# A hybrid two-block network on one core: the recurrence's three lanes shifted by 8 rounds each, four attention heads moved to the end of the mixer

### What is the reference?

```python
def dilated_attention(q, k, v, rel_bias_table):          # 12 heads of 64
    for window, dilation in ((128, 1), (512, 4), (2048, 16)):
        o, lse = dilated_pattern(q, k, v, rel_bias_table, window, dilation)
        ...
    weights = softmax(stack(lses), axis=0)
    return sum(weights[..., None] * stack(outs), axis=0)

def rwkv7_scan(r, decay, k, v, kk, a):                   # 12 heads of 64, 256 steps
    def step(state, inp):
        r_t, w_t, k_t, v_t, kk_t, a_t = inp
        sa = einsum('bhvk,bhk->bhv', state, -kk_t)
        state = (state * w_t[:, :, None, :] + sa[..., None] * (kk_t * a_t)[:, :, None, :]
                 + v_t[..., None] * k_t[:, :, None, :])
        return state, einsum('bhvk,bhk->bhv', state, r_t)
...
    y = rwkv7_scan(r, decay, k, v, kk, a)
    mean = mean(y, axis=-1)
    y = (y - mean) * rsqrt(mean((y - mean)**2) + RWKV_GN_EPS)
    y = y * ln_gain + ln_bias
    y = y + sum(r * k * r_k, axis=-1, keepdims=True) * v
    return y.reshape(b, s, C_WIDTH) * g
...
    oa = rmsnorm(dilated_attention(...), attn_out_gain)
    return concatenate([oa, ob, oc], axis=-1) @ w_out
```

### What does the change do?

Lane i of the recurrence begins with 8*i empty rounds, so its two jobs run from round 0, 8 or 16. Of the twelve attention heads the first eight stay at the beginning of the two side lanes; then come empty rounds, the finishing of the first three recurrence jobs, and the last four heads with the attention norm behind them. The gain and bias rows of the group norm (LNG, LNB) are put where other heads' q and k lay, and their loads wait for heads 6 and 7 instead of 10 and 11. No arithmetic is changed.

```diff
--- before.py
+++ after.py
@@ -951,7 +951,7 @@
         LORA = 0
         MASKS, PAIR = 6144, 7426
         GUP, YT, LE = 4096, 6144, (5632, 7680)
-        LNG, LNB = 0, C_W
+        LNG, LNB = Z_QK, Z_QK + 6 * S
         gup = rw(GUP, 2, C_W)
         yt = rw(YT, TB, C_W)
         level0_t = sp_(MASKS + 7 * P, P)
@@ -1384,21 +1384,41 @@
                            mean=col(2 * TB), var=col(2 * TB))
                       for i, (m, at) in enumerate(((sp_, 3328), (ar, 21248)))]
         DILATED = ((0, P), (P, S))
-        side_jobs = []
-        for n in range(A_H):
+        side_jobs, finishes = [], []
+
+        def head_job(n):
             j = Steps(head_lanes[n % 2]["chain"], pe="scores turned mixed", act="exp0 exp1 copied",
                       dve="max0 max1 neg recip put0 put1")
             j.kind, j.h, j.lane = "head", n, head_lanes[n % 2]
             side_jobs.append(j)
-        a_norm = Steps(head_lanes[1]["chain"], act="sq", pool="rstd", dve="sq1 mean x0 x1")
-        a_norm.kind, a_norm.lane, a_norm.ssq, a_norm.rstd = "norm", head_lanes[1], col(2), col(2)
-        finishes = []
-        for b in range(3):
+
+        def finish_job(b):
             lane = head_lanes[b % 2]
             j = Steps(lane["chain"], pe="fgate", act="fsq", dve=FIN_DVE, pool=FIN_POOL)
             j.kind, j.lane, j.made = "finish", lane, rk_jobs[b]
             finishes.append(j)
-        LANE_JOBS = [side_jobs[0::2] + [finishes[0], finishes[2]], side_jobs[1::2] + [a_norm, finishes[1]]]
+
+        HEADS_FIRST = 8
+        for n in range(HEADS_FIRST):
+            head_job(n)
+        for b in range(3):
+            finish_job(b)
+        for n in range(HEADS_FIRST, A_H):
+            head_job(n)
+        a_norm = Steps(head_lanes[1]["chain"], act="sq", pool="rstd", dve="sq1 mean x0 x1")
+        a_norm.kind, a_norm.lane, a_norm.ssq, a_norm.rstd = "norm", head_lanes[1], col(2), col(2)
+
+        class Pause:
+            kind = "pause"
+
+            def __init__(self, rounds):
+                self.rounds = rounds
+
+        OPENING_ROUNDS = 8
+        LANE_JOBS = [side_jobs[0:HEADS_FIRST:2] + [Pause(6), finishes[0], Pause(12), finishes[2], Pause(2)]
+                     + side_jobs[HEADS_FIRST::2],
+                     side_jobs[1:HEADS_FIRST:2] + [Pause(14), finishes[1], Pause(10)] + side_jobs[HEADS_FIRST + 1::2]
+                     + [a_norm]]
 
         def dilated_tensor(pe, j):
             lane, h = j.lane, j.h
@@ -1527,8 +1547,14 @@
         def late_gpsimd(pool):
             run(together(*[finish_gpsimd(pool, e.j, e.j, e.j.lane["var"], e.vb) for e in LATE]))
 
+        def rounds(n):
+            for _ in range(n):
+                yield
+
         def side_tensor(pe, j):
-            if j.kind == "head":
+            if j.kind == "pause":
+                yield from rounds(j.rounds)
+            elif j.kind == "head":
                 yield from dilated_tensor(pe, j)
             elif j.kind == "norm":
                 yield from attention_norm_tensor(pe, j)
@@ -2389,7 +2421,8 @@
                 e.wait_ge(j.dve, j.dve1)
 
         def mixer(e, recur, side):
-            run(together(*[one_by_one([recur(e, rk_jobs[b]) for b in (i, i + 3)]) for i in range(3)],
+            run(together(*[one_by_one([rounds(OPENING_ROUNDS * i)] + [recur(e, rk_jobs[b]) for b in (i, i + 3)])
+                           for i in range(3)],
                          *[one_by_one([side(e, j) for j in jobs]) for jobs in LANE_JOBS]))
 
         def on_all_lanes(e, part, made):
@@ -2739,7 +2772,7 @@
             sp.dma_start(sp_(MASKS, 8 * P), I["masks"][:, 0:8 * P]).then_inc(masks_in, 16)
             sp.dma_start(pair_mask, I["pair_mask"]).then_inc(masks_in, 16)
             sp.dma_start(gup, I["rwkv_g_up"][0].rearrange("(k p) n -> p k n", p=P)).then_inc(g_up_in, 16)
-            for j in side_jobs[-2:]:
+            for j in side_jobs[HEADS_FIRST - 2:HEADS_FIRST]:
                 sp.wait_ge(j.pe, j["scores"])
             sp.dma_start(ar(LNG, C_W), bcast("rwkv_ln_gain", 0, C_W)).then_inc(ln_in, 16)
             sp.dma_start(ar(LNB, C_W), bcast("rwkv_ln_bias", 0, C_W)).then_inc(ln_in, 16)
```

### Where does the old version spend its time?

How to read it: one execution, slowest core, us unless ns; L and a number is a source line. 1 busy time by engine, 2 the same in 40 slices (tenths; PEclk the granted TensorE clock), 3 DMA queues, 4 the chain that set the end, 5 groups by cost and what they waited for, 6 DMA issues and landing times.

```text
span 2466.5 us, 31575 instructions
## 1 busy us (share of the span) xinstructions
PE 2291.1 (93%) x13030; PEld 1986.6 (81%) x13030; DVE 1349.2 (55%) x1668; ACT 1049.3 (43%) x1308; POOL 52.2 (2%) x61
## 2 busy tenths in 40 slices
PE   7999997879976999999999999799998999999897
PEld 6888976768875888888888888688976879898676
DVE  5445655375565666666666444644455554444654
ACT  4433442323444544554455333533444343343542
POOL 0000010011000000000000000000000000000000
PEclk9999997979988999999999999899999999999998
DMA  8456520011642555555565555465530546554043
GB/s 284 155 178 211 178 81 1 1 30 35 230 146 85 172 187 187 187 187 187 187 204 189 199 191 188 146 213 172 186 103 8 180 154 227 173 190 158 1 132 124
DMA packets 234871, 373.03 MB, mean 151 GB/s; under 512 B 8280, under 2 KB 108165, under 8 KB 233477
## 3 DMA queue, kind: packets, MB, share of 16 engines
q1 hardware_dynamic: 228128, 360.41, 44.5%
q10 hardware_dynamic: 6628, 10.98, 1.3%
HBM read 369.25 MB, written 2.12 MB: 151 GB/s over the span
## 4 chain that ended last, share of the span: by engine, by line
PE 66%; DVE 6%; ACT 1%; issue 1%; DMA 0%; POOL 0%; DVEq 0%; ACTq 0%; SPq 0%
PE PS L433 16%; PE PS L400 13%; PE PS L402 13%; PE PS L401 13%; PE PS L436 8%; PE PS L1621 2%; DVE w_lo L334 1%; PE PS L1605 1%; DVE small L1658 1%; ACT w_hi L329 1%; DVE spare L1654 1%; DVE x L748 1%; PE PS L663 0%; PE PS L2216 0%; ACT spare L1633 0%
## 5 line engine op out<-in xcount | busy, mean ns | idle before, releaser
L334 DVE TENSOR_TENSOR w_lo<-raw,w_hi 128x2048 fp32r<-128x2048 f32 (+2 forms) x340 | 766.4, 2254 | 800.1 <-ACT w_hi L329 799.9
L329 ACT ACTIVATE w_hi<-raw 128x2048 fp32r<-128x2048 f32 (+2 forms) x340 | 641.0, 1885 | 858.6 <-PE PS L402 498.4
L433 PE MATMUL PS<-h_both,w_hi 128*128 128x512 f32 x1968 | 539.9, 396 | 1.3 <-DVE h_both L680 1.3
L400 PE MATMUL PS<-w_hi,h_both 128*128 128x512 f32 (+2 forms) x1344 | 512.2, 381 | 21.6 <-DVE h_both L685 12.0
L401 PE MATMUL PS<-w_lo,h_both 128*128 128x512 f32 (+2 forms) x1344 | 509.4, 379 | 0.0
L402 PE MATMUL PS<-w_hi,h_both 128*128 128x512 f32 (+2 forms) x1088 | 409.5, 376 | 0.0
L433 PEld LDWEIGHTS PS<-h_both,w_hi 128*128 128x128 f32 x1968 | 337.4, 189 | 47.7 <-DVE h_both L680 2.4
L436 PEld LDWEIGHTS PS<-h_both,w_lo 128*128 128x128 f32 x1968 | 302.7, 189 | 42.1
L436 PE MATMUL PS<-h_both,w_lo 128*128 128x256 f32 x1968 | 313.6, 281 | 0.0
L400 PEld LDWEIGHTS PS<-w_hi,h_both 128*128 128x128 f32 x1344 | 255.7, 190 | 70.6 <-DVE h_both L685 12.7
L401 PEld LDWEIGHTS PS<-w_lo,h_both 128*128 128x128 f32 x1344 | 255.5, 190 | 46.2
(11 more groups left out here) (481 smaller groups left out, 2029.3 us busy)
## 6 DMA issues: line engine op xcount, KB each, us to landing
raw<-in_w_in SPq DMA_DIRECT2D x132, 1024.0 KB, 5.1
raw<-in_ffn_w_up SPq DMA_DIRECT2D x176, 512.0 KB, 4.4
raw<-in_w_out SPq DMA_DIRECT2D x48, 1024.0 KB, 5.2
raw<-in_ffn_w_down SPq DMA_DIRECT2D x44, 1024.0 KB, 5.1
raw<-in_mem_wkv SPq DMA_DIRECT2D x8, 1024.0 KB, 7.0
raw<-in_mem_wq SPq DMA_DIRECT2D x4, 1024.0 KB, 5.5
raw<-in_mem_wo SPq DMA_DIRECT2D x4, 1024.0 KB, 5.0
raw<-in_w_in SPq DMA_DIRECT2D x4, 768.0 KB, 4.6
```

The lines of the kernel that those rows point to most:

```text
L329: act.activation(w_hi[:, slot % 2, :st.n], raw[:, slot, :st.n], ACT.Copy).then_inc(hi_made, 1)
L334: dve.tensor_tensor(w_lo[:, slot % 2, :st.n], raw[:, slot, :st.n], w_hi[:, slot % 2, :st.n].bitcast(F32), ALU.subtract).then_inc(lo_made, 1)
L400: pe.matmul(ps, l_hi, r_hi, start=start, stop=False, skip_group_check=skip)
L433: pe.matmul(sums, wh[:, k, cs], h_both[:, :, kk, :], start=kk == 0, stop=False, skip_group_check=True)
```

### How fast was the old version?

| | before |
|---|---|
| time, median of 3 (lowest to highest) | 2468.99 us (2468.49 to 2470.54) |
| profiled execution, its own time | 2468.21 us |
| its span in the profile | 2466.5 us |
| granted TensorE clock, mean | 0.961 |
| PE busy | 2291.1 us (93%) |
| PE weight loads busy | 1986.6 us (81%) |
| DVE busy | 1349.2 us (55%) |
| ACT busy | 1049.3 us (43%) |
| POOL busy | 52.2 us (2%) |

### What was expected?

Mixer: PE and DVE near 27 us a stage, in in-order queues, taken as 31; six stages 186 us plus a latency-bound 37 us for the last 16 rounds make 223 against 256 us. Kernel predicted 2436 us, range 2415 to 2462.

### Faster or slower?

Change in run time: +1.1%.

The changed kernel takes 2496.54 us (median of 4, 2494.52 to 2498.78) against 2468.74 us (2467.43 to 2470.54): a ratio of 1.0112, 95% interval 1.0100 to 1.0124, 28 us slower.

What follows compares the result with a forecast made beforehand.

Steps and rivals of the forecast that it cites:

- 33 us faster: Mixer, forecast total: 223 us after the change against 256 us before; chance 0.85 of faster by over 0.2%.
- 31 us for a stage of eight rounds: Mixer rounds 0 to 48, six stages: PE about 27 us, DVE 24 us, taken as 31 us each, 186 us together.
- 4 us for waiting: Mixer, each of six stages: PE and DVE both near 27 us in in-order queues, taken as 31 us.
- The last 16 rounds: Mixer rounds 48 to 64: bound by latency of matmuls and a 0.69 us operation, about 2.3 us a round, 37 us.
- the way to slower: Mixer: an opening's waits hold up two lanes, six times; at 40 us a stage, mixer 277, kernel 2490 us; chance 0.10.
- low only in the first opening: Mixer, PE clock: the first opening's low clock stays; PE's work in the stages was put at full clock.

### Why was the prediction wrong?

The kernel got 28 us slower (ratio 1.0112, interval 1.0100 to 1.0124), where 33 us faster was forecast. The main cause is the shift of the lanes itself. With the shift alone, all heads left in front, the kernel took 2503.78 us, 35 us over the kernel before; with the heads alone moved it took 2467.17 us, no change.

- **The shift takes away what the lanes shared.** Each engine works its program in order, one round of each lane after another. While three lanes are in the same step of the levels, DVE works on one lane's result while PE works on the next lane: PE waited 0.6 us in all for the levels' multiplies and sums, and was busy 32.4 of 33.0 us. In different steps, one lane's short chain stands ahead of another lane's ready work, and these waits rose to over 30 us. In the changed kernel a level's product ended at 477.26 us and the sum on it ran at 481.23 us, with an opening's steps and another lane's copy in between. That the mismatch costs time without any longer program to speak of was tested: a shift of only 1 round adds 2 rounds to 48 and costs 24 us. A shift of 4 adds 8 rounds and costs 64 us, the shift of 8 adds 16 and costs 35 us, so the cost doesn't follow the rounds. Why 4 is the worst is not shown, beyond the 14 of its 64 us that are table loads. The page "Perfetto Trace Analysis" of the Trainium skill (section "Tensor Engine Instruction (MATMUL, LD_WEIGHTS)") says that DVE, ACT and GpSimd run their queues strictly in order; the timelines here agree, as in the shift of 4, where a scan stood behind another lane's product and PE waited 6.33 us.

- **The step that failed: 31 us for a stage of eight rounds with one lane in its opening and the others in levels.** The sum took what PE and DVE have to do in such a stage (27 and 24 us), and 4 us for waiting. The six stages took 223.5 us, 37.3 each. PE was busy 28.5 us of each and DVE 20.3, near what the sum had; PE's idle time was 8.8 us a stage, where 4 had been allowed. An opening isn't hidden by being put beside other work when it holds up that work. In the steady middle of the changed kernel, 157 us, PE was busy 120 us and DVE 87, and neither bounded it.

- **The last 16 rounds, forecast at 37 us as bound by latency, took 62.5: the second term that failed.** The four heads and the norm were left out of it. With the shift alone, where neither stands there, these rounds took 42.8 us. With the four heads PE was busy 28.5 of 32.5 us in the first eight of them. In the last eight the attention norm stood on DVE ahead of the last lane's last multiply, PE was idle for 4.19 us, and the mean granted clock over these 30 us was 0.72, between its two levels. With the norm two rounds later the clock of that end was 1.00, the last 16 rounds took 53.3 us and the ratio to before was 1.0081 instead of 1.0112, some 8 us of the 28. So of the 25.5 us over the forecast some 6 are the lone lanes' chains, some 10 the heads and some 9 the place of the norm.

- **Where the time of the shift lies.** The rounds with fewer than three lanes, the first and the last 16, hold a third of the recurrence's work of every kind, which is 85 us at the pace of the 256 us before; the 32 rounds in the middle hold the rest, 171 us. With the shift alone the ends took 107.3 us and the middle 180.7, so some 22 us were lost at the ends and some 10 in the middle, though the first 16 rounds hold over half of the heads there and the last 16 none. In the changed kernel the ends took 129 us and the middle 157, 14 less than its share; but there some ten of the twelve heads stand in the ends, so that gain is in part only work moved out of the middle.

- **What the forecast had as the way to slower was the right mechanism.** It said that an opening's waits hold up the two lanes behind it, six times instead of twice, and gave 40 us a stage and 2490 us in all. The stages took 37.3 on average and the end more than it had, so that its total, 7 us off, is near by two errors of opposite sign. It was given a chance of 0.10, though the profile already had the signs: in nearly a third of the opening stretches PE was idle, between short links of chains in queues that work in order.

- **The clock was expected to be low only in the first opening.** In that one it was 0.69. Behind it, it rose, but not to full: 0.90 on average up to the last 16 rounds, and 0.72 over the last 30 us. Over the whole mixer it was 0.86, hardly more than the 0.85 before, and PE was idle for 64.6 of 286 us of the changed mixer and 46.9 of 256 us before.

- **The table loads were a rival that fell.** The shift takes ScalarE from 3 to 11 table loads of 1.28 us in the mixer. With the sigmoids replaced by exponentials, so that ten went, the changed kernel took 2496.72 us, no less. The Trainium skill ("ScalarE: Activation LUTs", section "What ACT_TABLE_LOAD costs") puts a switch at 1283 ns and a drain of about 1380 ns, 2.66 us together; the trace agrees on the 1283 ns and shows no drain: with a shift of 4 a load began 0.01 us after the instruction before it ended, and the next began 0.02 us after the load. By the page's figure the eight added loads would be an estimated 21 us. The measurement decides: they were hidden here. With the lanes shifted by 4 rounds ten loads were worth 14 us; there two of them stood in the chain that kept PE idle for 6.33 us.

What stays open is how much of the loss at each end is the missing lanes and how much the different steps of those that are left. The shift by 1 shows that different steps alone can cost 24 us; no run takes them away and keeps the ends.

### What carries over to other kernels?

In this kernel, lanes in step on in-order queues covered each other's handovers. Before putting them out of step to fill an idle engine, ask what each engine finds next in its queue, and whether that lane's result is ready by then; busy times alone give only the lower bound. Try a shift of one step first: it costs little to build, has no ends, and shows whether the mismatch itself is harmful, though not how much at a larger shift (1, 4 and 8 rounds cost 24, 64 and 35 us). Count the side jobs in every stretch too: four heads made the last 16 rounds some 10 us longer. And look at what a moved side job stands ahead of: a norm of 4 us before the last lane's last step cost 8.

### What did the runs show of the hardware?

A table load of ScalarE was 1283 ns on average in every group of loads. With the shift by 4, one began at 393.75 us, where the instruction before it had ended at 393.74, and the next began at 395.05, within 0.03 us of the load's end. Whether loads cost anything depended on the place: ten of them were worth 0 us, within some 4, in the shift by 8 and 14 us in the shift by 4.

A single PE wait of 4.19 us near the end was followed by matmuls at the lower clock: the eight of L1093 took 2.08 us, where the eight of L1084 before the wait took 1.06 us, and the same eight of L1093 took 1.16 us when the norm stood two rounds later. The granted clock was 1.00 up to 618 us and 0.50, the lower of its two levels (1.2 and 2.4 GHz), from 620 to 632 us.
